# One core, a two-layer hybrid step: the place of the turned queries and keys, and of the state's preparation, in TensorE's order

### What is the reference?

```python
h = rms_norm(x, norm_mix) * (1 + sc1) + sh1
gq, gk, gv, gg, glr, conv_in, nq, nk, nv = split(h @ w_in)
# gated linear attention (GLA): within the chunk, and from the initial state s0, in two directions
o = attn @ v + (q * exp(cumsum(log_a))) @ s0
state = (k * exp(b_last - b)).T @ v            # the context's final state is an output
# the neighbourhood attention group
q = rms_norm(to_heads(nq), na_q_norm); k = rms_norm(to_heads(nk), na_k_norm)
na = attention(q, k, nv)
x = x + g1 * (concat(gla, conv, na) @ w_out)
x = x + g2 * moe(modulated rms_norm(x))
```

### What was edited?

In the program of TensorE, the first unit of v is multiplied ahead of the turned queries and keys, the second behind them; ScalarE's copies follow that order. The keys turned for the final state, the suffix sums, and the two products of head 2 with the initial state are multiplied ahead of the last `outputs`, which adds its product to theirs.

```diff
                 last.then_inc(s["convT_shown"], 1)
+                project(I_V, slice(0, 1))
                 pe.wait_ge(s["nq_ready"], past("nq_ready") + 1)
...
                 last.then_inc(s["nT_shown"], 1)
-                project(I_V)
+                project(I_V, slice(1, 2))
                 ada_step(2)
...
+                def prior(a, e):
+
+                    hh = 2 * a + e
+                    for dr in range(2):
+                        mm(bank(3, DV * hh, DV * (hh + 1)), qd[:, a, dr, :], s0[:, dr, hh, :], start=(dr == 0), stop=False)
+
                 def outputs(g):
...
-                        last = mm(out, att[:, a, e, :], v[:, st, DV * hh:DV * (hh + 1)], start=True, stop=(st == 0))
-                        if st == 1:
+                        last = mm(out, att[:, a, e, :], v[:, st, DV * hh:DV * (hh + 1)], start=(g < 7 or e > 0),
+                                  stop=(st == 0 or (g == 7 and e == 0)))
+                        if st == 1 and (g < 7 or e > 0):
                             for dr in range(2):
                                 last = mm(out, qd[:, a, dr, :], s0[:, dr, hh, :], start=False, stop=(dr == 1))
...
-                outputs(7)
-
                 pe.wait_ge(s["E_ready"], past("E_ready") + 8)
...
                 last.then_inc(s["st_pre"], 1)
+                prior(1, 0)
+                outputs(7)
...
                 keep_ada(1)
+                kept(LAST_UNIT[I_V] - 1)
                 act.wait_ge(s["nT_shown"], past("nT_shown") + 1)
...
-                kept_all(I_V)
+                kept(LAST_UNIT[I_V])
                 keep_ada(2)
```

### Where does the old version spend its time?

The page is one execution under the profiler, slowest core; times in us unless marked ns, Lnnn a source line. Parts: engine busy times, 40 slices in busy tenths (PEclk is TensorE's granted clock), DMA queues, the critical chain, the costliest instruction groups (busy, mean ns, idle before and its releaser), DMA issues.

```text
span 1492.5 us, 27324 instructions
## 1 busy us (share of the span) xinstructions
PE 1383.9 (93%) x11786; PEld 716.8 (48%) x11787; DVE 377.2 (25%) x1047; ACT 256.9 (17%) x481; POOL 108.4 (7%) x351
## 2 busy tenths in 40 slices
PE   4999998999899999999979997989999999899996
PEld 4665855444344444444456575643444444344442
DVE  3281446011111111111136526341111111111112
ACT  1414214111111111111113321331111111111110
POOL 7300800000000000000000034000000000000000
PEclk9999998999999999999989999999999999999999
DMA  9664940999999999999865673059999999999995
GB/s 354 199 233 172 386 157 25 423 420 420 421 420 411 416 421 408 420 420 421 365 229 160 245 263 117 8 245 421 421 421 408 421 415 421 400 422 420 399 421 207
DMA packets 110168, 499.08 MB, mean 334 GB/s; under 512 B 14928, under 2 KB 20956, under 8 KB 60636
## 3 DMA queue, kind: packets, MB, share of 16 engines
q1 hardware_dynamic: 109532, 496.19, 82.9%
q0 software_dynamic: 384, 1.05, 0.3%
q10 hardware_dynamic: 128, 0.03, 0.0%
HBM read 495.15 MB, written 2.10 MB: 333 GB/s over the span
## 4 chain that ended last, share of the span: by engine, by line
PE 77%; DVE 10%; DMA 8%; ACT 2%; issue 2%; POOL 0%; SPq 0%; POOLq 0%; DVEq 0%; ACTq 0%
PE ps L1001 25%; PE ps L1027 10%; PE ps L1020 10%; PE ps L987 8%; DMA ring<-in_exp_w_up 7%; PE ps L705 4%; PE ps L875 4%; DVE ring L1480 3%; PE ps L812 2%; PE ps L702 2%; PE ps L946 2%; PE ps L354 2%; DVE ring L1545 2%; DMA store<-in_exp_w_up 1%; PE ps L655 1%
## 5 line engine op out<-in xcount | busy, mean ns | idle before, releaser
L1001 PE MATMUL ps<-ring,h 128*32 128x512 f32 x2720 | 376.8, 604 | 25.6 <-DMA ring<-in_exp_w_up 15.7
L1001 PEld LDWEIGHTS ps<-ring,h 128*32 128x32 f32 x2720 | 110.8, 112 | 249.9 <-issue 249.9
L1020 PE MATMUL ps<-ring,work 128*32 128x512 f32 x1360 | 199.6, 598 | 3.1 <-DVE store L1717 1.6
L1001 PE MATMUL ps<-store,h 128*32 128x512 f32 x608 | 191.4, 613 | 7.8 <-issue 4.4
L1027 PE MATMUL ps<-store,work 128*128 128x512 f32 x416 | 192.4, 605 | 1.6 <-DVE store L1725 1.6
L987 PEld LDWEIGHTS ps<-tm,work 128*128 128x128 bf16 x2496 | 144.4, 98 | 44.3 <-issue 43.1
L987 PE MATMUL ps<-tm,work 128*128 128x128 bf16 x2496 | 156.9, 219 | 0.3 <-ACT h L1343 0.2
L1027 PEld LDWEIGHTS ps<-store,work 128*128 128x128 f32 x416 | 74.7, 189 | 120.0 <-issue 116.5
L1715 DVE TENSOR_TENSOR work<-work,ps 128x256 f32<-128x256 f32 x52 | 21.9, 422 | 411.1 <-ACT work L1358 411.1
L1717 DVE COPY store<-ps 128x512 f32<-128x512 f32 x52 | 36.0, 692 | 328.9 <-PE ps L1020 328.9
L1358 ACT ACTIVATE work<-ps 128x256 f32<-128x256 f32 x52 | 20.0, 384 | 482.3 <-PE ps L1001 482.3
(11 more groups left out here) (301 smaller groups left out, 1150.8 us busy)
## 6 DMA issues: line engine op xcount, KB each, us to landing
ring<-in_exp_w_gate SPq DMA_DIRECT2D x102, 1024.0 KB, 15.2
ring<-in_exp_w_up SPq DMA_DIRECT2D x102, 1024.0 KB, 17.6
ring<-in_exp_w_down SPq DMA_DIRECT2D x102, 1024.0 KB, 15.4
ring<-in_w_ada SPq DMA_DIRECT2D x24, 2048.0 KB, 11.8
store<-in_exp_w_gate SPq DMA_DIRECT2D x26, 1024.0 KB, 15.5
store<-in_exp_w_up SPq DMA_DIRECT2D x26, 1024.0 KB, 17.5
work<-in_exp_w_down SPq DMA_DIRECT2D x26, 1024.0 KB, 14.7
ring<-in_w_in SPq DMA_DIRECT2D x6, 2048.0 KB, 12.5
```

The lines of the kernel that those rows point to most:

```text
L1001: last = mm(ps[first:first + TILE, 4, :], X_e[:, b, kt, first:first + TILE], gate_up(slot, kt), start=(kt == 0), stop=(kt == KT - 1))
L1020: last = mm(ps[first:first + TILE, 7, :], turn[:, P * j + first:P * j + first + TILE], down(slot, j, half), start=(j == 0), stop=(j == 1))
```

### How long did it take before?

| what | value |
|---|---|
| time, median of 3 runs | 1491.07 us (1490.84 to 1494.81) |
| profiled execution: its own time / its span | 1494.33 us / 1492.5 us |
| TensorE (PE) busy | 1383.9 us, 93% of the span |
| VectorE (DVE) / ScalarE (ACT) busy | 377.2 us, 25% / 256.9 us, 17% |
| chain that ended last | PE 77%, DVE 10%, DMA 8%, ACT 2%, issue 2% |
| 16 products of 512 columns per unit of v, both units, in layer 1 | 13.90 us |
| normed queries and keys written by VectorE (L1494), layer 0 | 100.54 to 101.83 us |
| ScalarE's three copies of the turned ones (L1210 to L1212), layer 0 | 103.68 to 105.21 us |
| scaled keys for the final state written (L1563), layer 0 | 198.71 to 199.45 us |
| first products of the final state (L888), layer 0 | 202.46 us |
| gated outputs of stream 1 written (L1575), layer 0 / turned by TensorE (L899) | 205.20 us / 211.32 us |

### What was expected?

TensorE was taken as the bound where the change acts: 5.3 us from the first waits and 3.1 us from the second make 8.4 us, plus half a microsecond in layer 0, giving 1482.2 us, between 1479.0 and 1487.0 us.

### Faster or slower?

Faster: a run takes 0.6% less time than it did.

| | before | changed |
|---|---|---|
| time, median of 5 runs each | 1492.53 us (1490.84 to 1494.81) | 1482.35 us (1479.82 to 1486.17) |
| ratio changed / before, 95% interval | | 0.994 (0.9922 to 0.9957) |
| profiled execution: its own time / its span | 1494.33 / 1492.5 us | 1482.03 / 1480.3 us |
| TensorE busy | 1383.9 us | 1382.5 us |

The ratio is 9.0 us less, by its interval 6.4 to 11.6; the two medians differ by 10.2 us (3 runs of the kernel before stand ahead of the prediction; 5 are compared here). TensorE does the same work. First the page of the changed kernel: span, TensorE's busy time, granted clock and DMA rate in slices, the chain by engine.

The account below looks back on a forecast made before the run.

Parts of the forecast that it names:

- The first wait: Ahead of the normed queries and keys: first unit of v fills 2.66 and 2.65 us of waiting, 5.3 us saved.
- no new wait for the later turned values: Turned values come some 4 us later; ScalarE's copies need 1.5 us, covered by the second unit of v.
- The second wait: Ahead of the last selection: 1.56 us of moved work fills each wait of 2.75 and 3.08 us, 3.1 us saved.
- The values read next: After the second wait: gated outputs and scaled keys still come ahead of their readers; no size given.
- The experts pass it on: Expert stages: DMA nearly stopped ahead, buffers full, restarts when TensorE frees one, so the 8.4 us should be passed on.
- The rival: Expert stages: streams at about 420 GB/s set the time, 1491 us, or 1493 with a new wait; within 0.3%: 0.13.
- The clock in layer 0: Layer 0's v units after the wait: 14.76 us against 13.90 in layer 1, so about half a microsecond might come back.

Follow-up runs that it names:

- a second comparison: The changed kernel run again with no edit, beside the kernel before: 1483.39 us (6 runs) beside 1493.97 us (17 runs), ratio 0.9935.

### Why was the prediction right, and which term was off?

The prediction was 1482.2 us, in a range of 1479.0 to 1487.0; 1482.35 us was measured, and 1483.39 us in a second comparison. The main cause is the one it named: TensorE, which is the bound here, stood still in each layer for 2.65 us ahead of the normed queries and keys, and for 2.75 and 3.08 us ahead of the last selection. Useful work that waited for nothing now stands in these gaps. In the changed kernel's trace the first wait is gone and the second has 1.08 and 1.41 us left. By the ratios the time fell by 9.0 and 9.7 us, where 8.9 was forecast; that the two lie so close is in part luck, as the first interval goes from 6.4 to 11.6 us and one term of the sum, the clock, was wrong.

- **The first wait**, now filled by the first unit of v, was to go whole, 5.3 us in two layers, with no new wait for the later turned values. It is gone in both layers, and none came: ScalarE begins its copies 3.5 us later, counted from the convolution's turns (8.65 us behind their start, from 5.11), and the second unit of v, 7.03 us, covers them. With the unit of v moved alone the kernel took 1489.16 us, 5.1 us less than before by the ratio (3.0 to 7.2).
- **The second wait** was to take in 1.56 us in each layer: the keys turned for the final state, the suffix sums and the two products with the initial state. With these moved alone the way from the convolution's turns to the output projection is 1.56 us shorter in layer 0 (96.93 to 95.37) and 1.85 us in layer 1, but the time fell by only 0.9 us (2.5 less to 0.7 more). These runs had a lower mean clock than those of the kernel before beside them, 0.9743 to 0.9764. Set to the same clock by a line through all runs, the part is worth an estimated 3.4 us (2.1 to 4.7), the unit of v 6.4 and the whole change 10.1. So 3.4 us of shorter mixers are shown; that they are time of the kernel rests on the estimate. The values read next still come ahead of their readers, as was forecast: in layer 0 the scaled keys are written by 195.63 us for products at 197.11, and the gated outputs of stream 1 by 201.38 us for turns at 205.97.
- **The experts pass it on**, as was forecast: ahead of each stage the DMA had all but stopped (25 and 8 GB/s), and by the program a buffer is filled again when TensorE has freed it. A delay of 7.03 us put into each mixer of the changed kernel made it some 16 us slower, with some 4 us either way (at equal clock an estimated 14.3; 14.1 were put in), and TensorE's waits ahead of the experts' products came to 30.4 us in the changed kernel, 30.9 us with the delay and 30.3 us before. The rival, that the streams at 420 GB/s set the end, is out.
- **The clock in layer 0** is the term that was off. The prediction counted half a microsecond for it, since the v units behind the wait ran slower in layer 0 than in layer 1, 14.76 us against 13.90. That compared 31 products with 32, as the row of 14.76 us ends with its window; all 32 took 15.19 us, 1.29 more than in layer 1. In the traces the term is larger still: 6.09 us came out of layer 0's mixer, and the two waits account for 4.2. In layer 0 the lower clock goes only when both gaps are filled. With the v units moved alone, or the first wait filled with products that nobody reads, it fell behind the second wait instead (the first two products there took 0.79 and 0.80 us, from 0.49). With both waits filled by such products (at most 0.99 us of each is left) the granted clock was 1.00 behind each, and the mixers were 2.7 us shorter; but the kernel took 1494.93 us beside 1493.97, ratio 1.0006 (0.9996 to 1.0017). So the step "a little more may come back" was too small for the mixer and not borne out for the kernel: clock won there bought no time that could be measured, and the runs' mean clock, 0.9759 beside 0.9761, was no higher.

The Trainium skill, "TensorE: Matmul & The Clock Gate", section "HAM oscillation — how this bites in real kernels", says that a wait of TensorE for its data can lower its clock, so that the next products start slow. The trace agrees in layer 0 (granted clock 0.90 over the 17 us behind the wait of 2.66 us, 1.00 when it was filled), but behind the equal wait of layer 1 it stayed at 1.00.

Whether the whole exceeds its two parts stays open: by the ratios it is 9.0 and 9.7 us against 5.1 and 0.9, each uncertain by about 2 us, while at equal clock the estimate is 10.1 against 6.4 and 3.4, which is no excess. Where the clock won in the mixers is given back is seen in single traces only: over the 100 us from the output projection of layer 1 on the granted clock was 0.93 with both waits filled by idle products and 0.93 with the state's part moved alone, against 0.97 before and in the changed kernel. That the runs lose it there as a rule is not shown, since the stretches with the experts scatter by 3 to 5 us from one trace to the next.

### What carries over to other kernels?

Where the engine that sets the order waits for another, look a few lines further down its own program for work that does not need the awaited value, and price the move by the shorter of the wait and that work. Then follow the later of the two results to its reader, and see whether what comes behind hands an earlier end on: here the stopped DMA ahead of the experts suggested it, and a delay put in on purpose, handed on in full, bore it out. A clock that reads higher in one stretch is not yet time won: compare whole runs before it is counted. And where a run's mean clock moves its time by more than a small part of the change is worth, compare that part at equal clock.

### What did the runs show of the hardware that was not expected?

The lower clock of layer 0 is not tied to one wait. With a standstill of 2.64 to 2.66 us left ahead of the normed queries and keys it came there (0.90 in the 17 us behind it, in two traces). Microsecond by microsecond the kernel before shows 0.50 from 103 to 106 us, the lower of TensorE's two levels (1.2 GHz), and 1.00 (2.4 GHz) again from 107 us on. With only the wait for the last selection left, 2.75 or 2.76 us, it came there (0.93 in the 20 us from 190 us with the unit of v moved alone; 0.91 with the first wait filled by idle products). In the four traces with at most 1.08 us of standing still at either place (both waits filled, the changed kernel twice, and with the delay) it came at neither. In layer 1 the clock stayed at 1.00 behind the first wait, 2.65 us, in the kernel before, and the lower clock came elsewhere: one group of pair products took 2.92 us in the kernel before and 3.11 and 3.22 us in the changed kernel, for 1.83 at full clock, behind a wait of only 1.43 to 1.45 us, which in other traces it followed at full clock. So the length of a wait alone does not tell whether the clock falls behind it.

Over the 29 runs of the kernel before, the mean granted clock lay between 0.972 and 0.979 and the time between 1487.97 and 1499.58 us, 0.76 us less for each 0.001 by a line through them; this scatter, larger than the second part of the change, is why that part's worth could not be read from the time alone.
